# Work at the openings of the feed-forward passes moved between engines, and rotary tables made in smaller pieces

## The diff under test

The product of x and the norm weight (`x_gain`) moves from GpSimd to ScalarE. The low part of the second pair's first operand goes to a buffer of its own instead of over the raw block, and is made earlier. The next pair's raw weights are asked for ahead of its staged `down` weights in the opening pair. The orders of GpSimd, ScalarE, VectorE and TensorE in the opening and the second pair change. The table arguments are made in nine pieces over pairs 2 to 10, not six over pairs 2 to 7, and the sines are taken at pair 10, not 9. Small copies go from VectorE to ScalarE and GpSimd.

```diff
+    SECOND_LO_PART = [rounded(f"second_lo_part{n}", "mix", at + D, D) for n, at in enumerate(HIDDEN_AT)]
+    second = lambda G: G % FFN_PAIRS == 1
+    operand_lo = lambda G, i: RAW_LO[G % 2][FIRST[i]] if opens(G) else SECOND_LO_PART[G % 2] if second(G) and i == 0 else OPERAND_LO[G % 2][i]
...
 def load_pair(G):                          # sync
+            def next_raw():
+                if G + 2 <= last:
+                    sp.wait_ge(strassen, pair_done(G))
+                    load_raw(G + 2)
+            if opens(G):
+                next_raw()
             if G < last:
                 sp.wait_ge(down_split, 2 * G + 1)
                 load_stage(G + 1, 0)
-            if G + 2 <= last:
-                sp.wait_ge(strassen, pair_done(G))
-                load_raw(G + 2)
+            if not opens(G):
+                next_raw()
...
 def low(G, *list_):                        # GpSimd
-                if not opens(G) and i < 3:
+                if not opens(G) and i < 3 and not (second(G) and i == 0):
                     pool.wait_ge(sum_ready, corners(G) + (4 if i == 2 else 3))
...
 def ffn(F):                                # GpSimd
                 if j == 0:
+                    low(G + 1, 0)
                     t3_difference(F)
                     t2_difference(F)
-                    low(G + 1, 0)
-                    low_t3(F)
-                    low(G + 1, 1)
-                    low_t4(F)
-                    low(G + 1, 2)
-                    down_low(G, 0)
-                    down_low(G, 1)
+                    low(G + 1, 1, 2)
+                    down_low(G, 0)
                     continue
-                low(G, 3)
-                corner_sums(G)
-                low(G, 4, 5, 6)
+                low(G, 3, 4)
+                if j == 1:
+                    down_low(G - 1, 1)
+                corner_sums(G)
+                if j == 1:
+                    low_t3(F)
+                low(G, 5)
+                if j == 1:
+                    low_t4(F)
+                low(G, 6)
...
-                if F == 0 and j in (2, 4, 6):
-                    rope_angle(j // 2 - 1)
-                if F == 0 and j in (3, 5, 7):
-                    rope_reduce(j // 2 - 1)
-                    rope_ends(j // 2 - 1)
+                if F == 0 and j in (2, 5, 8):
+                    rope_angle(j // 3)
+                    rope_reduce(j // 3, 0)
+                if F == 0 and j in (3, 6, 9):
+                    rope_reduce(j // 3 - 1, 1)
+                    rope_reduce(j // 3 - 1, 2)
+                if F == 0 and j in (4, 7, 10):
+                    rope_ends(j // 3 - 1)
...
+        def x_gain(F, *list_):              # ScalarE
+            for k in list_:
+                kk = HALF * (k % 4)
+                act.activation((UPPER if k < 4 else LOWER)[:, :, kk:kk + HALF], two_halves(x[:, k]), ACT.Copy,
+                               scale=col((COL_FFN1, COL_FFN2)[F % 2] + 8 * (F // 2) + k)).then_inc(xg_ready, 1)
...
 def ffn(F):                                # ScalarE
                 if j == 0:
-                    high_t1(F)
                     high(G + 1, 0)
+                    load_table(ACT.Sqrt)
+                    high_t1(F)
+                    act.wait_ge(mean_ready, c.next(mean_ready))
+                    act.activation(rms, rms, ACT.Sqrt).then_inc(root_ready, 1)
+                    load_table(ACT.Silu)
                     high_t3(F)
-                    x_root(ACT.Silu)
+                    silu(G, 0)
                     high(G + 1, 1)
                     high_t2(F)
-                    high_t4(F)
                     high(G + 1, 2)
                     down_high(G, 0)
-                    silu(G, 0)
-                    down_high(G, 1)
+                    high_t4(F)
                     continue
...
-                if F == 0 and j == 9:
+                if F == 0 and j == FFN_PAIRS - 1:
                     for m in range(3):
                         act.wait_ge(for_act, c.next(for_act))
                         act.activation(SIN[m], SIN[m], ACT.Sin, scale=cst(C_SIGN + m))
...
                     for i in range(4):      # TensorE
                         first_product(i)
-                        if i == 1:
+                        if i == (1 if F else 2):
                             x_sums(FFN_SQUARES[F % 2][1])
...
                     make_t1(F)              # VectorE
-                    sums(G + 1, 0, 1)
                     dve.wait_ge(sums_ready, c.next(sums_ready))
                     V.tensor_scalar(rms, bank[7], 1.0 / D, EPS, ALU.mult, ALU.add).then_inc(mean_ready, 1)
                     low_t1(F)
                     dve.wait_ge(root_ready, c.next(root_ready))
                     step(V.reciprocal(rms, rms))
-                    make_t4(F)
-                    sums(G + 1, 2, 3)
                     first_gate(G)
                     first_scaled(G)
-                    low_t2(F)
+                    sums(G + 1, 0, 1)
+                    if F % 2:
+                        dve.wait_ge(t_pool, 4 * F + 2)
+                    sums(G + 1, 2)
                     first_hidden(G)
                     parts(G, 0, bank[1])
+                    make_t4(F)
+                    if F % 2:
+                        dve.wait_ge(t14_ready, 2 * F + 2)
+                    sums(G + 1, 3)
+                    low_t2(F)
```

More of the change, by code:

```diff
@@ L379, in program @@
     operand = lambda G, i: RAW[G % 2][FIRST[i]] if opens(G) else OPERAND[G % 2][i]
-    operand_lo = lambda G, i: RAW_LO[G % 2][FIRST[i]] if opens(G) else OPERAND_LO[G % 2][i]
+    HIDDEN_AT = (7168, 13312)
+    SECOND_LO_PART = [rounded(f"second_lo_part{n}", "mix", at + D, D) for n, at in enumerate(HIDDEN_AT)]
+    second = lambda G: G % FFN_PAIRS == 1
+    operand_lo = lambda G, i: RAW_LO[G % 2][FIRST[i]] if opens(G) else SECOND_LO_PART[G % 2] if second(G) and i == 0 else OPERAND_LO[G % 2][i]
     opened = lambda G: G // FFN_PAIRS + (not opens(G))
@@ L405, in program @@
     W_DOWN_LO = [rounded(f"down_lo{n}", "mix", at, D) for n, at in enumerate((11264, 15360))]
-    HIDDEN_AT = (7168, 13312)
     HIDDEN = [rounded(f"ffn_hidden{n}", "mix", at, 4 * T).rearrange("p (f s n) -> p f s n", f=2, s=2) for n, at in enumerate(HIDDEN_AT)]
@@ L894, in out_low @@
             pool.tensor_tensor(q["lo"], q["raw"], q["hi"].bitcast(F32), ALU.subtract).then_inc(piece_split, 1)
[L896 to L903, removed]
         def t3_difference(F):
@@ L950, in rope_angle, with rope_reduce @@
             step(pool.tensor_scalar(rnd, rnd, -ROUND, 1.0, ALU.add, ALU.mult))
-        def rope_reduce(n):
+        def rope_reduce(n, part):
             ang, tmp, rnd = SIN[n], COS[n], SIN[2] if n < 2 else posf
-            for part in TWO_PI:
-                step(pool.tensor_scalar(tmp, rnd, part, 1.0, ALU.mult, ALU.mult))
-                step(pool.tensor_tensor(ang, ang, tmp, ALU.subtract))
+            step(pool.tensor_scalar(tmp, rnd, TWO_PI[part], 1.0, ALU.mult, ALU.mult))
+            step(pool.tensor_tensor(ang, ang, tmp, ALU.subtract))
         def rope_ends(n):
@@ L970, in ffn @@
                 if j == 0:
+                    low(G + 1, 0)
                     t3_difference(F)
                     t2_difference(F)
-                    low(G + 1, 0)
+                    low(G + 1, 1, 2)
+                    down_low(G, 0)
+                    continue
+                low(G, 3, 4)
[3 more added lines that the diff above has]
+                if j == 1:
                     low_t3(F)
-                    low(G + 1, 1)
+                low(G, 5)
+                if j == 1:
                     low_t4(F)
-                    low(G + 1, 2)
-                    down_low(G, 0)
-                    down_low(G, 1)
-                    continue
-                low(G, 3)
-                corner_sums(G)
-                low(G, 4, 5, 6)
+                low(G, 6)
                 if G not in LAST_OF_RUN:
@@ L989, in ffn @@
                 down_low(G, 1)
-                if F == 0 and j in (2, 4, 6):
-                    rope_angle(j // 2 - 1)
-                if F == 0 and j in (3, 5, 7):
-                    rope_reduce(j // 2 - 1)
-                    rope_ends(j // 2 - 1)
+                if F == 0 and j == 1:
+                    pool.wait_ge(consts_in, 48)
+                    pool.tensor_tensor(G12, cols[:, COL_FINAL:COL_FINAL + KC], cols[:, COL_N1:COL_N1 + KC], ALU.mult)
+                if F == 0 and j in (2, 5, 8):
[6 more added lines that the diff above has]
+                    rope_ends(j // 3 - 1)
         def mixed(b, F):
@@ L1000, in mixed @@
                 out_low(lows[n])
[L1001 to L1005, removed]
+            low(G, 0, 1, 2, 3)
         for l in range(LAYERS):
@@ L1012, in _ @@
                 low(FFN_PAIRS * F, 3)
-            x_gain(F, *range(KC))
             ffn(F)
@@ L1119, in x_parts, with squares_and_gains @@
                                scale=col((COL_FFN1, COL_FFN2)[F % 2] + 8 * (F // 2) + k)).then_inc(x_high, 1)
```

(51 more changed lines are left out.)

## The computation

```python
D_MODEL, SEQ, DEPTH, D_FF = 1024, 512, 2, 2816

def rmsnorm(x, g):
    return x * lax.rsqrt(jnp.mean(x * x, axis=-1, keepdims=True) + EPS) * g

def swiglu(x, wg, wu, wd):
    return (jax.nn.silu(x @ wg) * (x @ wu)) @ wd

def rope_tables(positions, rot_dim):
    inv_freq = 1.0 / (ROPE_THETA ** (jnp.arange(0, rot_dim, 2) / rot_dim))
    ang = positions[..., None] * inv_freq
    return (jnp.cos(ang), jnp.sin(ang))

for l in range(DEPTH):
    x = x + 0.5 * swiglu(rmsnorm(x, ffn1_norm[l]), ffn1_wg[l], ffn1_wu[l], ffn1_wd[l])
    ...                                    # three attention mixers, which read the tables
    x = x + o @ w_out[l]
    x = x + 0.5 * swiglu(rmsnorm(x, ffn2_norm[l]), ffn2_wg[l], ffn2_wu[l], ffn2_wd[l])
...                                        # second block: attention, recurrence, 16 experts
```

## Where the time went without the edit

| | |
|---|---|
| time, median of 3 runs | 3097.58 us (3093.46 to 3098.6) |
| profiled execution, its time | 3089.53 us |
| profiled execution, span | 3087.7 us |
| mean granted TensorE clock | 0.975 |
| TensorE matmul busy | 2870.5 us (93%) |
| VectorE busy | 2041.3 us (66%) |
| GpSimd busy | 1714.1 us (56%) |
| ScalarE busy | 1126.0 us (36%) |

### One profiled run, no edit

How to read it: one execution, slowest core, us unless ns; L and a number is a source line. 1 busy time by engine, 2 the same in 40 slices (tenths; PEclk the granted TensorE clock), 3 DMA queues, 4 the chain that set the end, 5 groups by cost and what they waited for, 6 DMA issues and landing times.

```text
span 3087.7 us, 47935 instructions
## 1 busy us (share of the span) xinstructions
PE 2870.5 (93%) x19208; PEld 2316.2 (75%) x19208; DVE 2041.3 (66%) x2756; ACT 1126.0 (36%) x2063; POOL 1714.1 (56%) x1000
## 2 busy tenths in 40 slices
PE   6998999999899989999999989999998687999987
PEld 5988876667899979999676769999787676555443
DVE  7977686766799879997857569997555765112111
ACT  4333332544333343333325443334335751111111
POOL 7899845456788878886544578886443550000000
PEclk9999999999999999999999999999999888999999
DMA  3232223001323222323220022223230005999997
GB/s 151 89 114 85 96 82 123 1 2 69 123 83 123 88 77 92 113 90 130 82 83 1 28 82 104 101 102 135 82 123 22 21 4 212 405 423 423 424 424 328
DMA packets 51768, 412.43 MB, mean 134 GB/s; under 512 B 5728, under 2 KB 5984, under 8 KB 24416
## 3 DMA queue, kind: packets, MB, share of 16 engines
q1 hardware_dynamic: 51408, 408.03, 33.8%
q0 software_dynamic: 144, 1.38, 0.1%
HBM read 407.29 MB, written 2.10 MB: 133 GB/s over the span
## 4 chain that ended last, share of the span: by engine, by line
PE 71%; DVE 9%; DMA 6%; POOL 6%; issue 4%; ACT 3%; SPq 0%; DVEq 0%; ACTq 0%; POOLq 0%
PE banks L1883 8%; PE banks L1884 8%; PE banks L1885 8%; PE banks L1812 6%; PE banks L1681 5%; PE banks L2180 5%; PE banks L1900 5%; PE banks L1901 5%; DMA experts<-moe_w 5%; PE banks L1902 5%; PE banks L1760 3%; PE banks L2191 3%; PE banks L1950 2%; PE banks L1978 2%; DVE small L2670 2%
## 5 line engine op out<-in xcount | busy, mean ns | idle before, releaser
L931 POOL TENSOR_TENSOR ring_lo<-ring,w_hi 128x1024 fp32r<-128x1024 f32 x256 | 718.8, 2820 | 136.7 <-ACT w_hi L1085 78.7
L1085 ACT ACTIVATE w_hi<-ring 128x1024 fp32r<-128x1024 f32 x256 | 270.5, 1057 | 451.3 <-PE banks L1885 422.9
L1900 PE MATMUL banks<-ffn_hidden,down_hi 128*128 128x512 f32 x704 | 280.3, 398 | 17.0 <-DVE x L2571 16.9
L2571 DVE SCALAR_TENSOR_TENSOR x<-banks,x 128x512 f32<-128x512 f32 x352 | 228.9, 683 | 84.1 <-PE banks L1902 82.6
L1901 PE MATMUL banks<-ffn_hidden,down_hi 128*128 128x512 f32 x704 | 278.3, 395 | 0.0
L1902 PE MATMUL banks<-ffn_hidden,down_lo 128*128 128x512 f32 x704 | 277.9, 395 | 0.0
L1883 PE MATMUL banks<-t_lo,w_hi 128*128 128x256 f32 x960 | 271.7, 283 | 0.0
L1884 PE MATMUL banks<-t_hi,w_hi 128*128 128x256 f32 x960 | 269.5, 281 | 0.0
L1885 PE MATMUL banks<-t_hi,ring_lo 128*128 128x256 f32 x800 | 225.4, 282 | 0.0
L1883 PE MATMUL banks<-lower_lo,w_hi 128*128 128x256 f32 x640 | 184.9, 289 | 29.3 <-POOL even_sums L931 20.3
L2180 PE MATMUL banks<-experts,mix 128*64 128x256 f32 x1520 | 190.0, 391 | 16.6 <-DMA experts<-moe_w 16.6
(11 more groups left out here) (444 smaller groups left out, 8212.5 us busy)
## 6 DMA issues: line engine op xcount, KB each, us to landing
experts<-moe_w SPq DMA_DIRECT2D x47, 2048.0 KB, 17.8
ring<-ffn_w SPq DMA_DIRECT2D x43, 2048.0 KB, 7.5
experts<-moe_w SPq DMA_DIRECT2D x48, 1024.0 KB, 18.5
ring<-mix_w SPq DMA_DIRECT2D x24, 1536.0 KB, 6.5
ring<-second_w SPq DMA_DIRECT2D x16, 1536.0 KB, 6.3
ffn_more<-ffn_w SPq DMA_DIRECT2D x44, 512.0 KB, 3.8
mix<-ffn_w SPq DMA_DIRECT2D x44, 512.0 KB, 8.0
expert_table<-moe_w SPq DMA_DIRECT2D x16, 1024.0 KB, 14.9
```

What stands on the lines that cost most here:

```text
L931: pool.tensor_tensor(operand_lo(G, i), operand(G, i), operand_hi(G, i).bitcast(F32), ALU.subtract).then_inc(w_split, 1)
L1085: act.activation(operand_hi(G, i), operand(G, i), ACT.Copy).then_inc(w_high, 1)
L1900: mm(bank[4 + q % 4], w_hi, g[:, f, 1], start=f == 0, stop=False)
L2571: V.scalar_tensor_tensor(x[:, q], bank[4 + q % 4], 0.5, x[:, q], ALU.mult, ALU.add).then_inc(down_used, 1)
```

## Timing with the edit

The kernel now needs 1.7% less time.

The changed kernel takes 3041.56 us (median of 4 runs, 3040.51 to 3048.58) against 3098.09 us before (3093.46 to 3098.68). The ratio is 0.9826, 95% interval 0.9808 to 0.9843: faster by 56.5 us. The profiled executions stand closer together: 3089.53 us before, 3042.07 us after, spans 3087.7 and 3040.3 us, 47.4 us apart.

The account below looks back on a forecast made before the run. TensorE is busy for 93% of the span, so only its idle time can be won. Tables -17, openings -39 and late tables +7 sum to -49 us on 3097.6, taken as 3050 us, range 3034 to 3070.

Parts of the forecast that it names:

- That only idle time of TensorE can be won, and that it lies in these two places: TensorE is busy 93% of the span; five waits at feed-forward openings and the first pass's table making total 70.7 us.
- Tables, forecast -17: First feed-forward pass: cutting the longest GpSimd table piece from 13.2 to some 7 us removes three 6.0 us TensorE waits: -17.
- Openings, forecast -39: Openings of the four feed-forward passes: 53 us of TensorE waits go, 14 come back for VectorE's sums: -39 us.
- all 53 us of waits there: TensorE's waits at the four feed-forward openings: what is left of 70.7 us after some 17.5 put down to the tables.
- The three means: At the openings: own buffer for an earlier split, gains off GpSimd, weights asked for earlier; no separate sizes given.
- VectorE's three sums ahead of the hidden half, estimated at 3 to 4 us an opening, 14 in all: At each opening VectorE makes three sums before the hidden half that frees TensorE's bank: 3 to 4 us, 14 in all.
- Late tables, forecast +7: End of first pass: last table piece and ScalarE's sines come later, so the mixer starts some 7 us later, once.
- The way to the slower side: Reordered VectorE queue holds TensorE some 8 us longer at four openings, late tables cost 12, against 17 won: about 3125; slower 0.04.

## Looking back

### Why the prediction was right, and where its terms were off

The change makes the kernel faster, 3041.56 us against 3098.09; 3050 was forecast, with a range of 3034 to 3070. The main cause is that TensorE no longer waits for queues that feed it in two places of the feed-forward passes: where GpSimd makes the tables in the first pass, and in the first three pairs of each pass. The table pairs shrink by 23.7 us, and the first three pairs of all four passes by 35.4 us, from 419.8 to 384.4. Together that is more than the 47.4 us by which the profiled spans differ; some 10 us come back in the first pass's last pair and in the first mixer.

1. **That only idle time of TensorE can be won, and that it lies in these two places**: right in the place, not in the kind. The four passes shrank by 58.5 us. Of these 42.9 were idle time of TensorE, and 15.5 were busy time (1407.2 to 1391.7 us), as its granted clock rose from 0.96, 0.99, 0.98 and 0.99 to 0.98, 1.00, 0.99 and 1.00. Over the whole span the busy time fell by only 5.8 us, since it grew by 9.8 in the mixers and the second block.

2. **Tables, forecast -17**: the mechanism was right, the size was not. A table piece of 13.2 us held up a split of an operand, and the cut pieces (4.2 to 4.5 us each at the longest) do not. But the three pairs fell from 39.2, 39.8 and 38.7 us to 30.9, 31.0 and 32.1, and with the small pieces as the only change to 30.9, 31.0 and 31.0 (16.5 us off the whole kernel after what the late sines took back). The term took each wait at its own length of 6 us. The granted clock was 0.91 over such a pair, and 1.00 in its neighbours: during each wait it fell to 1.2 GHz instead of 2.4, for 6.8 us, and TensorE worked through 4.5, 5.9 and 3.5 us of that. So the pairs lost 24.4 us to waits of 17.8. The Trainium skill, page "TensorE: Matmul & The Clock Gate", section "HAM oscillation — how this bites in real kernels", prices time at the lower clock at half its length; by that three times 6.8 us would be an estimate of 10.2 us. Measured is 6.6 (24.4 - 17.8), since part of that time was idle anyway: half of the 13.9 us that TensorE worked through is 7.0.

3. **Openings, forecast -39**: the forecast took all 53 us of waits there as gone and let 14 come back. The sum was about right (-35.4), and partly by luck: idle time fell by only 29.8 us, and the clock, which the forecast left out, gave 5.5 more. How it was put together was wrong too. The three means were listed side by side, as if each brought its part.
   - The move of the gains to ScalarE brings nothing: with the gains back on GpSimd the kernel was 56.4 us faster than before, with the whole change 56.5. GpSimd did them while TensorE was busy with the opening's own products.
   - The earlier load alone brought 6.9 us. On the new queues it brings 28.1: with it put back the change was worth 28.4 us, not 56.5. The openings with pairs 1 and 2 say the same without the rest of the kernel: the early load alone took 9.5 us off them, all edits but the load 5.6, and both together 35.4. Before the change two chains ended at nearly the same time in the second pair: VectorE behind the late weights (13.4 us of idle time), and GpSimd, with eleven splits in a row, among them three (T3, T4 and the second `down` split) ahead of operands that TensorE needed sooner. Taking away one uncovers the other: the second pair of the second pass took 44.9 us before, 42.6 with the load alone, 45.6 with all but the load, and 35.3 with both. In the change those three splits stand behind the second pair's fourth and fifth operands.
   - The buffer of its own is small: without it the kernel was 49.0 us faster than before. The interval overlaps that of the whole change, and by the traces the buffer carries some 5 us, at most 11.
   - By subtraction the new orders are then the partner of the load. They were not run alone, and neither were the small copies that left VectorE, so their own size is argued and not shown.

4. **VectorE's three sums ahead of the hidden half, estimated at 3 to 4 us an opening, 14 in all**: right in size where it happened, and it happened in two openings of four. TensorE waited 3.6 us for the hidden half in the first pass and 3.9 in the third, 7.4 in all, and not at all in passes 2 and 4; before the change this wait was 4.4 us over the four passes. What else was left came from waits that the forecast did not have: 4.8 us behind the first pass's gate, which stands ahead of the three sums, 8.2 behind ScalarE's copies of corners, and 6.4 still behind the additions to x.

5. **Late tables, forecast +7**: 3.8 us in the last pair of the first pass, with a wait of 4.1 us at the mixer's first product. With each table piece and the sines one pair earlier the first pass took 378.9 us instead of 370.8, as ScalarE then stood 6.3 us for the last piece with corner copies behind it; so that place is no better. The first mixer took 5.9 us more as well. That is the clock: TensorE was busy for 320.7 us there instead of 314.9, 13.7 us of it at 1.2 GHz, and none before. It is not the tables' doing: with the small tables alone the mixer took 332.1 us (+1.5), and with only the order of the loads changed, and the tables as before, 337.6 (+7.0, with 20.5 us at 1.2 GHz). Why the clock fell in the one execution and not in the other stays open.

6. **The way to the slower side** (the new VectorE queue holds TensorE longer than the old waits did) did not happen. A share of it did: the second pair's gain went partly to the third, which takes 32.7 us instead of 31.1 in passes 2 and 4, since GpSimd now does there what it put off.

The forecast sum was 49 us; the spans differ by 47.4 and the medians by 56.5. The second block, which the change does not touch, differs by 4.3 us between the two profiled executions, and the first mixer differed by 7 between two kernels that run it alike, so some 5 us of any such comparison are not the change's. That the forecast fell so close is in part luck: the tables brought more than their term, and idle time in the openings less.

### What to carry to other kernels

When an engine waits for two chains that end at nearly the same time, mending one shows almost nothing (6.9 us) and mending both shows more than the sum: before dropping an edit that "did nothing", look whether its wait has moved to another engine. Cut side work on a helper engine to the slack of one period (here 31 us, with 25 to 27 us already taken), and price a wait of TensorE by how much longer its period is, not by the wait alone. Ask whose queue a wait blocks: an engine that stands for a late helper also holds everything listed behind it.

### What the hardware showed that was not expected

VectorE and GpSimd slow each other where both take two operands from the SBUF. In the second pass of the changed kernel VectorE's sums of raw weights take 1.22 us while GpSimd is idle, and 3.4 us while it works (timeline of VectorE):

```profile
737.34 1.22 DVE L2493 TENSOR_TENSOR ring<-ring 128x1024 f32<-128x1024 f32 x1
738.48 1.22 DVE L2496 TENSOR_TENSOR mix<-ring 128x1024 f32<-128x1024 f32 x1
...
751.32 3.43 DVE L2493 TENSOR_TENSOR ring<-ring 128x1024 f32<-128x1024 f32 x1
754.67 3.42 DVE L2496 TENSOR_TENSOR ring<-ring 128x1024 f32<-128x1024 f32 x1
```

GpSimd's splits of the same size stretch from 2.4 to 3.4 us beside them (timeline of GpSimd):

```profile
747.93 2.39 POOL L934 TENSOR_TENSOR down_lo<-ffn_more,down_hi 128x1024 fp32r<-128x1024 f32 x1
750.27 6.74 POOL L930 TENSOR_TENSOR even_sums<-mix,w_hi 128x1024 fp32r<-128x1024 f32 x2
756.97 3.39 POOL L934 TENSOR_TENSOR down_lo<-mix,down_hi 128x1024 fp32r<-128x1024 f32 x1
```

Each takes about the sum of both (1.2 + 2.4 = 3.6, measured 3.4), which fits that they run by turns. The Trainium skill, page "SBUF — State Buffer", section "Who interferes with whom", says that a VectorE instruction with two SBUF inputs contends with a GpSimd instruction that reads the SBUF, and that the second to issue is blocked until the first is done; this trace agrees. The turns are not always fair. In the kernel without the buffer of its own, two of VectorE's 128x256 additions took 6.43 and 7.84 us, where the same ones took 0.4 to 2.4 us in the other kernels, while GpSimd's splits beside them ran one after the other at 2.4 us each, undelayed. That they were blocked by it is argued from the overlap; if so, the block lasted over several of GpSimd's instructions, not over one.

The lock is part of why the early load alone brought little: it put VectorE's sums right beside GpSimd's busiest stretch, where two `down` splits took 3.37 us each instead of 2.4, and TensorE's wait for the split behind them grew from 1.2 to 3.6 us.
